# mLSTM turn: scaled state of the second chunk ahead of the silu, state's update ahead of the output, zeroes first

### What does this kernel compute?

```python
proj = jnp.dot(h, w_in) + b_in
hq, hf, hi, hz, mu, mz, mo, mi, mf = jnp.split(proj, SPLIT_IDX, axis=-1)
...
ext = jnp.concatenate([buf, mu], axis=1)
conv = conv_general_dilated(ext, conv_w, ...) + conv_b      # width 4, along the tokens
xc = silu(conv)
q = _blockdiag(xc, wq); k = _blockdiag(xc, wk) * MLSTM_DH ** -0.5; v = _blockdiag(mu, wv)
# per chunk, with decay matrix Dm, inter, wC and dec worked out from the gates mi, mf:
s = einsum('bthd,bjhd->btjh', qc, kc) * Dm
num = inter * einsum('bthk,bhkv->bthv', qc, C) + einsum('btjh,bjhv->bthv', s, vc)
den = inter * einsum('bthk,bhk->bth', qc, nv) + sum(s)
h = num / maximum(abs(den), exp(-m_t))
C_new = dec * C + einsum('bjh,bjhk,bjhv->bhkv', wC, kc, vc)
n_new = dec * nv + einsum('bjh,bjhk->bhk', wC, kc)
...
h_m = sigmoid(mo) * h_m
y_m = (_head_rms(h_m, mnorm_g) + skip * xc) * silu(mz)
out = x + gate * jnp.dot(concatenate([y_h, y_m]), w_out)
```

### Which lines change?

It moves instructions within the queues of three engines, and adds and removes none.

- ScalarE: the square of chunk 0 and the scaled state of chunk 1 stood between the two silus of mz; they now stand ahead of both.
- VectorE, in each chunk: the state's update now stands ahead of the output.
- VectorE: the two multiplications sxc now stand behind chunk 3.
- GpSimd: the zeroes for `muX` stood behind the products of the turn; they now stand ahead of them. The condition is the same three turns, f = 6, 11 and 16.

```diff
@@ pool_m
             for it in range(NM + 2):
                 f, n = it, it - 1
                 front, back = f < NM, 0 <= n < NM
+                if front and f % 5 == 1 and f > 1:
+                    e.wait_ge(s["cv_p"], 2 * f - 2)
+                    e.wait_ge(s["V_p"], banks_before(f - 1))
+                    e.memset(muX[:, :, 0:3], 0.0)._wait_ge(s["muX_v"], 4 * (f // 5)).then_inc(s["pz_g"])
                 for p in outs(it):
...
                 if front:
                     hm, j, tok0, T, sample = m_unit(f)
-                    if j == 1 and hm:
-                        e.wait_ge(s["cv_p"], 2 * f - 2)
-                        e.wait_ge(s["V_p"], banks_before(f - 1))
-                        e.memset(muX[:, :, 0:3], 0.0)._wait_ge(s["muX_v"], 4 * hm).then_inc(s["pz_g"])
@@ act_m
                 if front:
                     act_m_mu(e, f, 1)
+                if chunks:
+                    act_m_sq(e, n, 0)
+                    act_m_Cg(e, n, 1)
                 if front:
...
                         e.activation(out=smz[:, kc, :], in_=m_bank_of("mz", f, kc)[:, 0:T], func=AF.Silu,
                                      bias=P[:, 2 * hm + kc, 5:6])._wait_ge(s["mz_p"], 2 * f + kc + 1).then_inc(s["smz_a"])
-                        if kc == 0 and chunks:
-                            act_m_sq(e, n, 0)
-                            act_m_Cg(e, n, 1)
-                elif chunks:
-                    act_m_sq(e, n, 0)
-                    act_m_Cg(e, n, 1)
@@ dve_m_chunk
             c = 4 * pgroups(n) + i
-            e.wait_ge(s["mO_p"], c + 1)
-            if i == 0 and pgroups(n):
-                e.wait_ge(s["hn_v"], out_index(n) - (1 if j == 1 else 0))
-            e.scalar_tensor_tensor(out=ho4[:, i, :], ...).then_inc(s["ho_v"])
             U = bUT.rearrange("p (a b) -> p a b", a=2)[:, :, 0:257]
...
                 e.scalar_tensor_tensor(out=Cst, in0=Cst, ...)._wait_ge(s["mU_p"], c + 1).then_inc(s["C_v"])
+            e.wait_ge(s["mO_p"], c + 1)
+            if i == 0 and pgroups(n):
+                e.wait_ge(s["hn_v"], out_index(n) - (1 if j == 1 else 0))
+            e.scalar_tensor_tensor(out=ho4[:, i, :], ...).then_inc(s["ho_v"])
@@ dve_m
+                if chunks:
+                    dve_m_chunk(e, n, 3)
+                    if n % 5 != 4:
+                        dve_m_kx(e, n + 1, 0)
+                if front:
                     for kc in range(2):
                         k0 = 2 * hm + kc
                         e.tensor_scalar(out=sxc[:, kc, :], in0=xc[:, kc, 0:T], scalar1=P[:, k0, 17:18], ...).then_inc(s["sxc_v"])
-                if chunks:
-                    dve_m_chunk(e, n, 3)
-                    if n % 5 != 4:
-                        dve_m_kx(e, n + 1, 0)
-                if front:
                     dve_m_v(e, f, 0)
```

More of the change, by code:

```diff
@@ L1599, in dve_m_chunk @@
             c = 4 * pgroups(n) + i
-            e.wait_ge(s["mO_p"], c + 1)
-            if i == 0 and pgroups(n):
-                e.wait_ge(s["hn_v"], out_index(n) - (1 if j == 1 else 0))
-            e.scalar_tensor_tensor(out=ho4[:, i, :], in0=to2[n % 2][:, i, 0:257], scalar=1.0, in1=bO[:, 0:257], op0=ALU.add, op1=ALU.mult).then_inc(s["ho_v"])
             U = bUT.rearrange("p (a b) -> p a b", a=2)[:, :, 0:257]
@@ L1614, in dve_m_chunk @@
                                        op1=ALU.add)._wait_ge(s["mU_p"], c + 1).then_inc(s["C_v"])
+            e.wait_ge(s["mO_p"], c + 1)
+            if i == 0 and pgroups(n):
+                e.wait_ge(s["hn_v"], out_index(n) - (1 if j == 1 else 0))
+            e.scalar_tensor_tensor(out=ho4[:, i, :], in0=to2[n % 2][:, i, 0:257], scalar=1.0, in1=bO[:, 0:257], op0=ALU.add, op1=ALU.mult).then_inc(s["ho_v"])
         def dve_m_round(e, n, i):
@@ L1766, in dve_m @@
                         e.tensor_copy(out=k[:, kc, :], in_=m_bank_of("k", f, kc)[:, 0:T])._wait_ge(s["k_p"], 2 * f + kc + 1).then_inc(s["k_v"])
[L1767 to L1770, removed]
                 if chunks:
@@ L1775, in dve_m @@
                 if front:
+                    for kc in range(2):
+                        k0 = 2 * hm + kc
+                        e.tensor_scalar(out=sxc[:, kc, :], in0=xc[:, kc, 0:T], scalar1=P[:, k0, 17:18], scalar2=None,
+                                        op0=ALU.mult)._wait_ge(s["xc_a"], 2 * f + kc + 1).then_inc(s["sxc_v"])
                     dve_m_v(e, f, 0)
```

### Where does the old version spend its time?

One profiled execution on the slowest core, in us unless ns is written; L12 is line 12 of the kernel. 1 busy time (PEld: TensorE's weight loads), 2 busy tenths in 40 slices (PEclk: granted clock), 3 DMA queues, 4 the chain that ended last, 5 costly groups with the idle time before them and its releaser, 6 DMA issues.

```text
span 1222.0 us, 21143 instructions; the slowest of 8 cores (1201.7 to 1222.0 us)
## 1 busy us (share of the span) xinstructions
PE 920.3 (75%) x6698; PEld 515.3 (42%) x6698; DVE 640.9 (52%) x1294; ACT 455.6 (37%) x864; POOL 310.2 (25%) x440
## 2 busy tenths in 40 slices
PE   1266887587867777655498879887988798889997
PEld 1233645253535354433254444443444444444443
DVE  3253656556556464645235563556354735556655
ACT  2335342434343424322254434443444434423222
POOL 4221040505050506052412222222222322230000
PEclk9978978688879788857599979896998699879999
DMA  9992022231523322233412451245124344466743
GB/s 176 220 207 53 2 38 70 57 86 37 109 48 95 64 79 56 71 80 87 126 42 76 107 117 46 71 102 122 31 81 110 96 80 113 107 162 119 192 162 115
DMA packets 88344, 116.40 MB, mean 95 GB/s; under 512 B 7930, under 2 KB 69918, under 8 KB 87728
## 3 DMA queue, kind: packets, MB, share of 16 engines
q1 hardware_dynamic: 73776, 88.81, 25.8%
q0 software_dynamic: 14464, 26.24, 13.8%
HBM read 105.46 MB, written 35.81 MB: 116 GB/s over the span
## 4 chain that ended last, share of the span: by engine, by line
PE 57%; DVE 16%; DMA 8%; issue 7%; ACT 6%; POOL 4%; DVEq 0%; POOLq 0%; ACTq 0%; SPq 0%
DVE arena L707 4%; DMA arena<-w_ada 4%; PE bD L517 3%; PE bA L517 3%; PE bC L1874 3%; PE bD L1874 3%; PE bC L517 3%; PE bA L1874 2%; PE bB L1874 2%; POOL mixT L1176 2%; PE bC L1224 2%; PE bB L1224 2%; PE bB L517 2%; PE bA L1224 2%; PE bD L1224 2%
## 5 line engine op out<-in xcount | busy, mean ns | idle before, releaser
L495 POOL TENSOR_TENSOR arena<-arena,rowmask_s 64x2048 bf16<-64x2048 bf16 x8 | 41.7, 5213 | 233.7 <-DVE arena L770 233.7
L1621 DVE SCALAR_TENSOR_TENSOR arena<-arena,gbc,bUT 128x512 f32<-128x512 f32 x64 | 47.6, 744 | 79.5 <-PE bUT L1338 79.5
L1603 DVE SCALAR_TENSOR_TENSOR arena<-arena,bO 128x257 f32<-128x257 bf16 x64 | 26.9, 421 | 91.5 <-PE bO L1309 86.5
L682 ACT ACTIVATE arena<-arena 128x512 bf16<-128x512 f32 x32 | 20.2, 630 | 142.3 <-DVE arena L755 142.3
L707 DVE TENSOR_TENSOR_SCAN arena<-msk,arena 128x512 f32<-128x512 f32 (+1 forms) x40 | 62.2, 1605 | 11.4 <-ACT arena L639 11.4
L1176 POOL TENSOR_TENSOR mixT<-arena 128x512 bf16<-128x512 f32 (+1 forms) x40 | 38.7, 988 | 97.3 <-DVE arena L1741 97.3
L517 PE MATMUL bA<-hT,wbuf 128*128 128x512 bf16 (+1 forms) x208 | 47.9, 380 | 19.0 <-DVE mixT L918 13.2
L475 POOL TENSOR_TENSOR mixT<-mixT,arena 128x512 bf16<-128x512 bf16 (+1 forms) x40 | 39.1, 994 | 73.2 <-DMA arena<-rsd 73.1
L517 PE MATMUL bC<-hT,wbuf 128*128 128x512 bf16 (+1 forms) x200 | 43.1, 363 | 15.3 <-ACT arena L629 15.3
L517 PE MATMUL bD<-hT,wbuf 128*128 128x512 bf16 (+1 forms) x200 | 50.4, 402 | 5.1 <-DVE mixT L885 5.1
L793 DVE TENSOR_TENSOR arena<-arena,bUT 128x512 f32<-128x512 f32 x32 | 22.0, 688 | 59.0 <-PE bUT L535 53.0
(11 more groups left out here) (482 smaller groups left out, 2331.5 us busy)
## 6 DMA issues: line engine op xcount, KB each, us to landing
arena<-sC SPq DMA_DIRECT2D x64, 256.0 KB, 2.7
oCs<-arena SPq DMA_DIRECT2D x64, 256.0 KB, 2.4
arena<-xp SPq DMA_DIRECT2D x16, 512.0 KB, 10.4
ohs<-arena SPq DMA_DIRECT2D x8, 1024.0 KB, 5.8
arena<-rsd SPq DMA_DIRECT2D x32, 256.0 KB, 3.4
wbuf<-xp SPq DMA_DIRECT2D x16, 512.0 KB, 4.3
wbuf<-w_h POOLq DMA_DIRECT2D x12, 512.0 KB, 7.3
mixT<-w_ada POOLq DMA_DIRECT2D x5, 1024.0 KB, 24.2
```

The source lines that it names most:

```text
L495: e.tensor_tensor(out=kexp, in0=kdtok2[m % 2][0:64, 0, :].unsqueeze(1).to_broadcast([64, 16, 128]), in1=rowmask.unsqueeze(2).to_broadcast( ...
L1621: e.scalar_tensor_tensor(out=Cin[r % 3], in0=Cin[r % 3], scalar=gbc[:, 16 + b, hm:hm + 1], in1=bUT.rearrange("p (a b) -> p a b", a=2)[:, : ...
```

### What were the times without the change?

| | |
|---|---|
| median of 3 runs | 1226.06 us (1225.23 to 1229.71) |
| profiled execution | 1223.61 us, span 1222.0 us on the slowest core, 1201.7 to 1222.0 on all |
| TensorE matmul busy | 920.3 us (75%) |
| VectorE busy | 640.9 us (52%) |
| ScalarE busy | 455.6 us (37%) |
| GpSimd busy | 310.2 us (25%) |
| chain that ended last | PE 57%, DVE 16%, DMA 8%, issue 7%, ACT 6%, POOL 4% |
| granted TensorE clock, mean | 0.858 on the slowest core, 0.867 at most |

### What happened to the run time?

New time over old: 0.9729, so faster.

The changed kernel takes 0.9729 of the time before (95% interval 0.9682 to 0.9776), which is 33.2 us of 1225.6 (27.5 to 39.0). The forecast was 35.2 us less and 1190.5 us; the three undisturbed runs took 1190.89, 1192.93 and 1200.40 us. (A fourth had one die at a lower clock throughout and is left out here.) The profiled execution took 1190.89 us, with spans of 1181.7 to 1189.3 us over the cores, against 1201.7 to 1222.0 before.

The account below looks back on a forecast made before the run. TensorE bounds the mLSTM stage, chiefly L1309 waiting behind ScalarE's silu, with a lower clock after it. 35.8 - 1.2 + 0.6 = 35.2 us off 1226.06 gives 1190.9, forecast 1190.5; own range 1185 to 1196, with two rivals 1182 to 1209.5.

Parts of the forecast that it names:

- The main term: Turns f = 5h+3 and 5h+4: L1309 no longer waits behind the silu, second convolution waits 1.3 us; gain 35.8 us.
- the eight lengths: Chunk 1's L1305 to chunk 2's in turns f = 5h+3 and 5h+4: 87.10 us in all, forecast 6.41 us each.
- Its split: Of the 5.78 us a turn over the clean 5.11, 3.54 is idle time and 2.24 TensorE's lower clock.
- The rival with the falls in every turn: Clock falls all the same behind the new 1.3 us wait: gain 17.3 us, 1208.7 us; chance 0.17.
- the one in which the new wait comes at the first convolution: New wait one convolution sooner, 2.1 us, and the clock falls: 11.5 us, 1215 us; chance 0.04.
- The turn ends: Eight ends into f = 5h+3 and 5h+4: L1338 0.85 us earlier, but L1224 waits for L1594; loss 0.15 each, 1.2 us.
- The rival in which L1338's gain counts: L1224 isn't held by L1594, so 0.85 us counts at 12 turn ends: about 9 us more, 1182; chance 0.08.
- Part 4: GpSimd's zeroes first, turns f = 5h+1: convolution then waits for the silu instead of the memset; gain 0.2 us x 3 = 0.6.
- The long turns: Chunk 0 of a head's last prompt group to the next head's: silu move nothing, ends into sample turns taken as nothing.

Follow-up runs that it names:

- Part 1 alone: Kernel before with only ScalarE's square of chunk 0 and scaled state of chunk 1 put ahead of the silu: 0.9747 of before.
- the run with longer waits: Changed kernel with the first silu of mz made 0 to 3 more times in heads 0 to 3: waits about 1.3 to 3.6 us, falls 4, 8, 15, 16 of 16.
- Part 2 alone: Kernel before with only VectorE's state update put ahead of the output in each chunk: 1.0023 of before.
- its undoing: Changed kernel with VectorE's output back ahead of the state's update, the other moves kept: 0.9704 of before.
- both other runs with part 1: The runs "Part 1 alone" (0.9747 of before) and "its undoing" (0.9704 of before).
- the two without it: The runs "parts 2, 3 and 4" (0.9962 of before) and "Part 2 alone" (1.0023 of before).
- parts 2, 3 and 4: Changed kernel with ScalarE's queue put back as before, the VectorE and GpSimd moves kept: 0.9962 of before.

### Why was the prediction right, and where it was off?

**The main term held.** The forecast put the eight lengths at 6.41 us and their gain at 35.8 us on core 4. They are 6.54 or 6.55 us seven times and 6.63 once, 52.4 us in all, so the gain there is 87.1 - 52.4 = 34.7 us. The missing 0.13 us a turn is the way from ScalarE's end to TensorE's start, for which I took 0.15 to 0.26 us from L1309: it is 0.36 us (684.80 + 0.69 = 685.49 to 685.85). Part 1 alone shows that this term is the change. Its split was a little off: the lengths before without a fall are 8.93 us on the mean, not 5.11 + 3.54 = 8.65, so the low clock made some 2.0 us of the 5.78 and not 2.24.

**The clock: right for nearly all.** The choice between 35.8 and 17.9 us hung on whether 1.3 us of wait lets the clock fall. It falls in 3 of 64. The sentence that no 1.3 us wait in the trace did it holds for core 4 alone and was too strong: on three other cores of the same trace the clock fell in 4 of 64 turn ends, behind 1.5 us once and 0.6 and 1.0 us three times, and the run with longer waits has it in 4 of 16. The rival with the falls in every turn is out, as is the one in which the new wait comes at the first convolution. The Trainium skill ("TensorE: Matmul & The Clock Gate", "A second HAM failure mode: psum-queue depth-cycling") tells of a kernel that cycles through PSUM banks and goes back and forth between the two levels because TensorE stops briefly and often between its groups. The trace doesn't bear this out for these turns: the changed kernel cycles through four banks with waits of 1.3, 0.5 and 0.8 us a turn, and 61 of 64 lengths show no fall.

**The turn ends: right, with a size.** L1338 at 0.47 us was forecast as about 0.5, and the new wait of L1224 was forecast. It lengthens the end by 0.09 us (7.71 to 7.80) in the first three heads on core 4, where I took 0.15. On the mean of the cores the ends became 0.13 us shorter all the same (7.94 to 7.81), as the falls in 4 of 64 are gone, which the sum had not looked for. The rival in which L1338's gain counts is out. Part 2 alone and its undoing show the cause: the output's place behind the update.

**Part 4 was mis-sized.** 0.6 us were forecast, from 0.2 us in three turns. In the turn of the earlier trace rows the wait is 2.31 us against 2.39 before:

```profile
848.51 0.69 ACT L1522 ACTIVATE arena<-bB,P 128x512 bf16<-128x512 f32 x1 [4.95 <-POOL mixT L1180]
...
849.55 1.02 PE L1240 MATMUL bB<-arena,convd 128*128 128x512 bf16 x4 [2.31 <-ACT arena L1522]
```

The memset is no longer the releaser, and the silu, which ends at 849.20, is 0.35 us away from the start, the same 0.35 us as above. In the other two turns the wait is 2.32 and 2.58 us, against 2.32 in both before. So the part gained 0.1 us in one turn and nothing in the others; why the third wait is longer wasn't tried.

**The long turns were priced at nothing, and cost 1.5 us each.** On core 4 the forecast's zero holds (136.7 us for the three before, 136.8 after). But on the mean of the cores they take 45.66 us against 44.13, so 4.6 us in all, and so do they in both other runs with part 1 (45.44 and 45.85), but not in the two without it (43.82 and 44.17). Two things go with it. Worked out from the granted clock over these turns, TensorE is at the lower level for 21.5 us of each, against 18.8 before and 15.2 with parts 2, 3 and 4; 2.7 us more at half speed would account for 1.4 us. And TensorE's waits in them grow from 6.6 us before to 7.0, 7.4 and 7.5 in the three runs with part 1, most of it at L1338, which waits for VectorE's update of the state (1.1 us before; 1.4, 1.7 and 2.0). The two are not simply added: with parts 2, 3 and 4 it is 3.6 us less at the lower level than before and 0.5 us less of waits, and these turns are only 0.3 us shorter. Why both grow when the turns before have no stall wasn't tried, so the cause of this cost stays open.

**The slowest core and the mean.** I made the sum on core 4, the slowest, and said that each core gains like it. The idle waits are the same on all, but not the low clock behind them: the eight lengths were 87.1 us there and 83.2 on the mean. The mean span fell by 25.0 us (1211.0 to 1186.0), the slowest by 32.7. On the mean the eight lengths gave 30.1 us, the turn ends 1.0 and the other turns 0.8, the long turns took 4.6, and the stage began 2.5 us later in this execution, though nothing ahead of it was changed. So it is partly luck that the forecast came so close: it was summed on the slowest core, whose eight lengths had 3.9 us more to give than the mean, and there the cost of the long turns doesn't show, as these were already 4.3 us longer than on the mean (136.7 against 132.4 for the three). The cores also became more alike: the stage took 469.4 to 485.0 us on them before and takes 447.5 to 451.0 now, and the spans lay 20 us apart and lie 8 us apart now.

### What carries over to other kernels?

In an engine's queue, an instruction that waits for a buffer holds all that stands behind it; put what a recurrence needs ahead of what only needs a free buffer, and look which bank or buffer then makes the same wait visible again. Before an update is put ahead of an output, follow both: here the output's reader freed the next turn's bank, and the earlier update shortened one wait and lengthened another by as much. A stall of TensorE is to be priced with the clock behind it, which here was about a third of its cost (2.0 of 5.78 us on the slowest core).

### What did the runs show of the hardware that I had not expected?

- Whether the clock falls is not settled by the length of the wait over a wide band: 4 of 16 at 1.3 to 1.4 us, 8 of 16 at 2.1 to 2.2, 15 of 16 at 2.9 to 3.0, 16 of 16 at 3.7, in one kernel and one execution, and 56 of 64 at 3.4 us in the kernel before.
- Two shorter waits close together can have a fall behind them too: with part 2 alone, 0.98 and 0.79 us at a turn end, the clock fell in 12 of 64 ends, nine of them with just these two.
- From ScalarE's end to a matmul's start it was 0.15 us before L1309 and 0.36 us before the convolution L1240, in the same kernel.
- With the stalls taken out of eight turns, TensorE was longer at the lower level in the three long turns (21.5 against 18.8 us each on the mean of the cores), one execution of each kernel.
